# An encoder layer on eight cores: w_ada as the stationary operand behind x, angle steps inside the down products, x back in 16 spaced pieces, and two buffers instead of three for probabilities

### Which function is being tuned?

```python
# x (8, 2048, 1024) f32; one layer; D_FF = 2816; matmul inputs are bf16 except those of adaLN and the norms
mod = (silu(c) @ w_ada + b_ada)                 # w_ada (1024, 9*1024) f32: shift, scale, gate of 3 sub-layers
h = rmsnorm(x, norm_ffn1) * (1 + sc1) + sh1
x = x + 0.5 * g1 * ((silu(h @ w1) * (h @ w3)) @ w2)
h = rmsnorm(x, norm_mix) * (1 + sc2) + sh2
x = x + g2 * token_mixing(h, positions, ...)    # differential attention and retention, gated and merged
h = rmsnorm(x, norm_ffn2) * (1 + sc3) + sh3
x = x + 0.5 * g3 * ((silu(h @ w1) * (h @ w3)) @ w2)
# attention, per head: two score maps, p = softmax(q k^T / 8), (p0 - lam p1) @ v
# rotary and retention angles: positions * inv, brought into [-pi, pi], then sin and cos
```

### What was edited?

- The first half of x leads both queues, four tiles each on SyncE and ScalarE. The 16 tiles of w_ada follow on SyncE. Each is the stationary operand of 8 fp32 matmuls against one column of silu(c), added up in PSUM: 128 such matmuls instead of VectorE's 16 steps and 16 matmuls.
- VectorE writes x times 1/rms for the first half into the room of the second half of x, all 16 tiles of it, with no wait for w_ada; scale and shift are then shared, even tiles on ScalarE and odd ones on VectorE. The second half of x is fetched tile by tile as these are used, and its squares begin at up step 12, not 4. Silu's table is loaded again before the scale and shift.
- Later w_ada terms sit at other places of the feed-forward layer (VectorE still does them).
- The angle steps are packed into down steps 0 to 5, the sines follow in down step 6, and GpSimd's last two tables wait for the norm of the mixer's groups 0 and 1 and their spill.
- The kept x comes back in 16 pieces, each released by a unit of the merge.
- Two buffers hold probabilities, so exponential J waits for the products with V of step J-2.

```diff
     ADP = [view(88 * K + i * 4 * K, F32, [1024]) for i in range(11)]
     ADP += [view(156 * K + i * 4 * K, F32, [1024]) for i in range(5)]
-    ACCA = [view(194 * K + i * 4 * K, F32, [1024]) for i in range(2)]
+    ACCA = view(194 * K, F32, [1024])
...
     WSA = view(194 * K, BF16, [NCH, 512]); WSB = view(132 * K, BF16, [NCH, 512]); WSC = view(202 * K, BF16, [NCH, 256])
-    PT = [view(146 * K + i * 2 * K, BF16, [2, 2, 256]) for i in range(3)]
+    PT = [view(146 * K + i * 2 * K, BF16, [2, 2, 256]) for i in range(2)]
     o = 128 * K + 256
...
+    def x_load(eng, c):
+        eng.dma_start(out=X1[:, 0:2, c, :], in_=x_v[:, c, 0:1024].rearrange("p (g s) -> p g s", g=2)).then_inc(
+            XL[0][c].sem, XL[0][c].up('in', 16))
...
     def sp_prologue(sp):
         sp.dma_start(out=PA, in_=pa_d).then_inc(PAL.sem, PAL.up('all', 16))
+        for c in range(0, NCH, 2):
+            x_load(sp, c)
...
                     WAL[g][k].sem, WAL[g][k].up('in', 16))
+        sp.wait_ge(ADA.sem, ADA.at(1))
+        sp_ada_load(sp, 2, 0)
+        sp_ada_load(sp, 2, 1)
         for c in range(NCH):
+            for g in range(2):
+                mod_wait(sp, g, c)
             sp.dma_start(out=X1[:, 2:4, c, :], in_=x_v[:, c, 1024:2048].rearrange("p (g s) -> p g s", g=2)).then_inc(
                 XL[1][c].sem, XL[1][c].up('in', 16))
         sp.dma_start(out=PB, in_=pb_d).then_inc(PBL.sem, PBL.up('all', 16))
...
         sp.dma_start(out=POSI, in_=pos_d).then_inc(POL.sem, POL.up('all', 16))
     def act_x_loads(act):
-        for c in range(NCH):
-            act.dma_start(out=X1[:, 0:2, c, :], in_=x_v[:, c, 0:1024].rearrange("p (g s) -> p g s", g=2)).then_inc(
-                XL[0][c].sem, XL[0][c].up('in', 16))
+        for c in range(1, NCH, 2):
...
     def act_prologue(act):
         act.wait_ge(PAL.sem, PAL.at('all'))
         act.activation(out=SC, in_=CT, func=AF.Silu).then_inc(SIC.sem, SIC.up('silu'))
...
-        else:
-            i = g * NCH + k
-            dve.wait_ge(WSTL[i % 2].sem, WSTL[i % 2].at((g, k)))
...
-            src = ADS[i % 2]
+        i = g * NCH + k
+        src, acc = ADS[i % 2], ACCA
+        dve.wait_ge(WSTL[i % 2].sem, WSTL[i % 2].at((g, k)))
         if k == 0:
-            if g == 0:
-                dve.wait_ge(SIC.sem, SIC.at('silu'))
-            if g >= 2:
-                dve.wait_ge(ADA.sem, ADA.at(0 if g == 2 else g - 1))
+            dve.wait_ge(ADA.sem, ADA.at(0 if g == 2 else g - 1))
             dve.tensor_scalar(out=acc, in0=src, scalar1=SC[:, 0:1], scalar2=None, op0=ALU.mult).then_inc(
                 ADV.sem, ADV.up((g, k)))
         else:
...
         return ps(5, 0, 8) if g == 1 else ps(7, 0, 8)
+    def pe_ada_direct(pe, g, k):
+        if g == 0 and k == 0:
+            pe.wait_ge(SIC.sem, SIC.at('silu'))
+        pe.wait_ge(WAL[g][k].sem, WAL[g][k].at('in'))
+        for j in range(8):
+            mm = pe.matmul(ada_ps(g)[:, j:j + 1], lhsT=ADP[g * NCH + k][:, j * 128:(j + 1) * 128], rhs=SC[:, k:k + 1],
+                           start=(k == 0 and j == 0), stop=(k == NCH - 1), skip_group_check=True)
+        if k == NCH - 1:
+            mm.then_inc(ADA.sem, ADA.up(g))
     def pe_ada(pe, g):
...
                               scalar2=None, op0=ALU.mult).then_inc(MODS.sem, MODS.up(('hg', n)))
-    ADA_PLACES = ([(0, 'u', i) for i in range(2 * NFC) if i % 2 or i == 38]
-                  + [(0, 'd', i) for i in range(0, 2 * NCH, 2)]
-                  + [(1, 'u', i) for i in range(2 * NFC - 2) if i % 2 == 0 or i in (35, 37, 39, 41)])
+    ADA_PLACES = ([(0, 'u', i) for i in range(9, 2 * NFC) if i % 2 or i in (30, 38)]
+                  + [(0, 'd', i) for i in range(2 * NCH) if i % 2 == 0 or i == 7]
+                  + [(1, 'u', i) for i in range(2 * NFC - 2) if i % 2 == 0 or i > 30])
...
     def sp_ffn1(sp):
-        sp.wait_ge(ADA.sem, ADA.at(1))
-        sp_ada_load(sp, 2, 0)
-        sp_ada_load(sp, 2, 1)
         for tg in range(2):
...
             if not (n == 'm' and g >= 2):
                 dve.wait_ge(FAD.sem, FAD.at((n, g | 1, NCH - 1)))
+        if n == 0 and g < 2:
+            dve.tensor_tensor(out=X1[:, 2 + g, c, :], in0=xblk(n, g, c), in1=FRS[0][g], op=ALU.mult).then_inc(
+                NMU.sem, NMU.up((n, g, c)))
+            return
...
-        act.activation(out=dst, in_=FTM[scr(n)][c % 2], func=AF.Identity, scale=NA[:, k * 8 + c:k * 8 + c + 1],
+        src = X1[:, 2 + g, c, :] if n == 0 and g < 2 else FTM[scr(n)][c % 2]
+        act.activation(out=dst, in_=src, func=AF.Identity, scale=NA[:, k * 8 + c:k * 8 + c + 1],
                        bias=MOD[:, 3 * k * 8 + c:3 * k * 8 + c + 1]).then_inc(HTD.sem, HTD.up((n, g, c)))
+    def dve_modulate_first(dve, g, c):
+        dve.wait_ge(NMU.sem, NMU.at((0, g, c)))
+        dve.tensor_scalar(out=HTG[0][g][:, c, :], in0=X1[:, 2 + g, c, :], scalar1=NA[:, c:c + 1], scalar2=MOD[:, c:c + 1],
+                          op0=ALU.mult, op1=ALU.add).then_inc(HTV.sem, HTV.up((0, g, c)))
...
-                    pool.wait_ge(ADV.sem, ADV.at((1, NCH - 1)))
+                    pool.wait_ge(ADA.sem, ADA.at(1))
                 for a, b in ((0, 6), (6, 11), (11, 17), (17, 22)):
...
             for g in range(2):
-                pe_square_sum(pe, n, g)
-            pe_ada(pe, 0)
-            pe_ada(pe, 1)
+                for k in range(NCH):
+                    pe_ada_direct(pe, g, k)
+                    if g == 0 and k in (5, 7):
+                        pe_square_sum(pe, n, (k - 5) // 2)
         for tg in range(2):
             for m in range(2 * NFC):
...
                 for k in range(NCH):
-                    if m < 2:
+                    if m < 2 and n == 0 and tg == 0:
+                        mod_wait(pe, half, k)
...
                 act_rs(act, n, g)
+            act.activation(out=LTMP[:, 6:7], in_=CT[:, 0:1], func=AF.Silu).then_inc(SIC.sem, SIC.up('again'))
             act.wait_ge(MODS.sem, MODS.at(('na', n)))
             for g in range(2):
-                for c in range(NCH):
+                for c in range(0, NCH, 2):
                     act_modulate(act, n, g, c)
         for tg in range(2):
             nn, ng = (n, 2) if tg == 0 else ('m', 0)
...
                 f, half, q = m // 2, m % 2, m % 2
...
-                if extra and 4 <= m < 36 and m % 2 == 0:
-                    act_square(act, nn, ng + (m - 4) // 16, (m - 4) // 2 % NCH)
+                if extra and m0 <= m < m0 + 32 and m % 2 == 0:
+                    act_square(act, nn, ng + (m - m0) // 16, (m - m0) // 2 % NCH)
...
                             act_rs(act, 'm', i // NCH)
                         act_modulate(act, 'm', i // NCH, i % NCH)
                         act_square(act, 'm', 2 + half, d)
+                        if i == 6:
+                            act_tables(act)
...
         if n == 0:
             for g in range(2):
-                for c in range(NCH):
-                    dve_ada_term(dve, g, c)
-                    if c:
-                        dve_square_add(dve, n, g, c)
-            dve_mod(dve, 0)
-            dve_mod(dve, 1)
+                for c in range(1, NCH):
+                    dve_square_add(dve, n, g, c)
             for g in range(2):
                 for c in range(NCH):
                     dve_normed(dve, n, g, c)
+                dve_mod(dve, g)
+            dve.wait_ge(MODS.sem, MODS.at(('na', n)))
+            for g in range(2):
+                for c in range(1, NCH, 2):
+                    dve_modulate_first(dve, g, c)
...
                 op=ALU.mult), 'ang')
-        if i == 1:
+        if i == 0:
             after('ang')
             step(dve.tensor_scalar(out=RTI, in0=RTC, scalar1=1.0 / TWO_PI, scalar2=None, op0=ALU.mult), 'ki')
             after('ki')
             step(dve.tensor_copy(out=RTM, in_=RTI), 'kf')
-        if i == 2:
+        if i == 1:
             after('kf')
             step(dve.scalar_tensor_tensor(out=RTC, in0=RTM, scalar=-CW1, in1=RTC, op0=ALU.mult, op1=ALU.add), 'r1')
-        if i == 3:
+        if i == 1:
             after('r1')
             step(dve.scalar_tensor_tensor(out=RTC, in0=RTM, scalar=-CW2, in1=RTC, op0=ALU.mult, op1=ALU.add), 'r2')
-        for base, dst, shift, w in ((4, RTS, 0.0, 's'), (9, RTC, math.pi / 2, 'c')):
...
         gs = pb('gs').rearrange("p (q d) -> p q d", q=2).unsqueeze(1).broadcast_to([128, NT, 2, 64])
+        pool.wait_ge(NMU.sem, NMU.at(('m', 0, NCH - 1)))
+        pool.wait_ge(SPL[0].sem, SPL[0].at('out'))
         pool.tensor_tensor(out=TAC.rearrange("p n q h d -> p n (q h) d"),
                           in0=RTC[:, 0].unsqueeze(2).broadcast_to([128, NT, 4, 32]), in1=gc,
                           op=ALU.mult).then_inc(ROP.sem, ROP.up('tac'))
         pool.wait_ge(ROP.sem, ROP.at('sn0'))
+        pool.wait_ge(NMU.sem, NMU.at(('m', 1, NCH - 1)))
+        pool.wait_ge(SPL[1].sem, SPL[1].at('out'))
         pool.tensor_tensor(out=TAS.rearrange("p n q h d -> p n q (h d)"),
```

(61 more changed lines are left out.)

### What did one profiled run look like?

The page is one execution under the profiler, slowest core; times in us unless marked ns, Lnnn a source line. Parts: engine busy times, 40 slices in busy tenths (PEclk is TensorE's granted clock), DMA queues, the critical chain, the costliest instruction groups (busy, mean ns, idle before and its releaser), DMA issues.

```text
span 1748.5 us, 28582 instructions; the slowest of 8 cores (1738.7 to 1748.5 us)
## 1 busy us (share of the span) xinstructions
PE 1604.5 (92%) x9917; PEld 806.9 (46%) x10072; DVE 765.8 (44%) x1460; ACT 637.3 (36%) x973; POOL 267.2 (15%) x350
## 2 busy tenths in 40 slices
PE   0399999999999798999999889998999999999999
PEld 0244444444444354556555554443444444444444
DVE  2544434344446584655566785344532222222111
ACT  1432212222123666777766783213512221211100
POOL 0000101000101251101245452101100001000100
PEclk9999999999999998999999999999999999999999
DMA  9946758777929012000100226655264454744633
GB/s 256 239 111 145 164 143 174 167 149 148 189 62 161 17 25 37 2 2 2 26 2 9 35 34 130 112 103 114 37 109 72 73 91 92 143 73 76 111 70 94
DMA packets 60970, 166.20 MB, mean 95 GB/s; under 512 B 6560, under 2 KB 10784, under 8 KB 60832
## 3 DMA queue, kind: packets, MB, share of 16 engines
q0 software_dynamic: 34416, 92.32, 33.8%
q1 hardware_dynamic: 24240, 67.85, 12.3%
q10 hardware_dynamic: 2176, 4.19, 0.9%
HBM read 239.87 MB, written 16.78 MB: 147 GB/s over the span
## 4 chain that ended last, share of the span: by engine, by line
PE 81%; DMA 6%; issue 5%; DVE 4%; ACT 2%; POOL 1%; ACTq 1%; DVEq 0%; POOLq 0%; SPq 0%
PE pp L535 16%; PE pp L563 16%; PE pp L539 16%; PE pp L843 8%; PE pp L1080 6%; PE pp L1550 5%; PE pp L1051 4%; PE pp L1595 3%; DMA arena<-xT 2%; DMA arena<-w_ada 2%; PE pp L1573 1%; PE pp L1564 1%; PE pp L335 1%; PE pp L932 1%; DVE arena L466 1%
## 5 line engine op out<-in xcount | busy, mean ns | idle before, releaser
L535 PE MATMUL pp<-arena 128*128 128x512 bf16 x1379 | 335.7, 383 | 11.3 <-DVE arena L632 4.8
L539 PE MATMUL pp<-arena 128*128 128x512 bf16 x1379 | 333.0, 382 | 1.9 <-issue 0.4
L563 PE MATMUL pp<-arena 128*128 128x512 bf16 x1379 | 303.3, 379 | 1.5
L632 DVE TENSOR_TENSOR arena<-arena,pp 128x512 bf16<-128x512 f32 x176 | 120.9, 688 | 404.9 <-PE pp L539 384.8
L590 ACT ACTIVATE arena<-pp 128x512 f32<-128x512 f32 x176 | 105.0, 597 | 477.9 <-PE pp L535 464.3
L1061 ACT ACTIVATE arena<-pp 128x1024 bf16<-128x1024 f32 x256 | 250.5, 1022 | 70.7 <-PE pp L1051 69.3
L535 PEld LDWEIGHTS pp<-arena 128*128 128x128 bf16 x1408 | 138.4, 99 | 180.2 <-issue 19.1
L539 PEld LDWEIGHTS pp<-arena 128*128 128x128 bf16 x1408 | 138.7, 99 | 168.8 <-issue 5.2
L563 PEld LDWEIGHTS pp<-arena 128*128 128x128 bf16 x1408 | 137.8, 98 | 167.5 <-issue 2.9
L843 PE MATMUL pp<-arena 128*128 128x512 bf16 (+1 forms) x849 | 173.7, 352 | 18.2 <-ACT arena L861 7.9
L1080 PE MATMUL pp<-arena 128*128 128x129 bf16 x2048 | 160.8, 221 | 9.2 <-DVE arena L1101 9.2
(11 more groups left out here) (141 smaller groups left out, 1274.0 us busy)
## 6 DMA issues: line engine op xcount, KB each, us to landing
arena<-w_ada SPq DMA_DIRECT2D x72, 512.0 KB, 8.2
arena<-f1w POOLq DMA_DIRECT2D x44, 512.0 KB, 9.2
arena<-f2w POOLq DMA_DIRECT2D x44, 512.0 KB, 8.4
x_kept<-arena SPq DMA_DIRECT2D x32, 256.0 KB, 7.8
arena<-x_kept SPq DMA_DIRECT2D x16, 512.0 KB, 14.7
outT<-arena SPq DMA_DIRECT2D x16, 512.0 KB, 6.8
arena<-f1w POOLq DMA_DIRECT2D x16, 384.0 KB, 13.2
arena<-f2w POOLq DMA_DIRECT2D x16, 384.0 KB, 12.5
```

The source lines that it names most:

```text
L535: mm = pe.matmul(ps(2 * q), lhsT=W1s[n][j % 3][:, k, fl * 128:(fl + 1) * 128], rhs=HTG[n][half][:, k, :], start=(k == 0), stop=(k == NCH - 1))
L539: mm = pe.matmul(ps(2 * q + 1), lhsT=W3s[n][j % 3][:, k, fl * 128:(fl + 1) * 128], rhs=HTG[n][half][:, k, :], start=(k == 0), stop=(k == N ...
L563: mm = pe.matmul(ps(4 + half), lhsT=W2s[n][j % 2][:, f, dl * 128:(dl + 1) * 128], rhs=GT[n][:, f, half * 512:(half + 1) * 512], start=(f = ...
L632: dve.tensor_tensor(out=GT[n][:, f, half * 512:(half + 1) * 512], in0=SL[n][q], in1=ps(2 * q + 1), op=ALU.mult).then_inc(GLU.sem, GLU.up(( ...
```

### How fast was the old version?

| | |
|---|---|
| time, median of 3 runs | 1745.28 us (1743.85 to 1950.75) |
| the profiled execution | 1750.26 us; span of its slowest core 1748.5 us, of all cores 1738.7 to 1748.5 us |
| TensorE busy | 1604.5 us, 92% of the span |
| VectorE, ScalarE, GpSimd busy | 765.8, 637.3, 267.2 us |
| chain that ended last | TensorE 81%, DMA 6%, issue 5%, VectorE 4%, ScalarE 2% |
| granted TensorE clock per core | 0.989 to 0.994 |
| TensorE busy in the first 60 us / 60 to 90 us | 2.05 / 16.7 us |
| HBM in 0 to 30 / 30 to 60 / 60 to 75 us | 220 / 287 / 220 GB/s |
| DVE, ACT busy from 700 to 1260 us | 325.5, 332.7 of 560 us |

### Did it help?

The kernel now needs 2.3% more time.

| | before | changed |
|---|---|---|
| time, median | 1747.35 us (4 runs) | 1787.95 us (4 runs, 1783.51 to 1790.89) |
| ratio, 95% interval | | 1.0227 (1.0211 to 1.0244) |
| the profiled execution | 1750.26 us, slowest core 0: 1748.5 us | 1788.61 us, slowest core 4: 1787.1 us |
| third up step starts | 95.46 us | 100.15 us |
| first scores start | 659.3 us | 659.5 us |

Medians are over all runs, one of the four before being slow (1950.75 us); ratios and their intervals are from the fast runs alone.

A forecast was written before the change was run, and what follows sets the result against it. The prediction took TensorE to bound the kernel almost everywhere (92% busy), attention included. Its sum, 1745 + 52 - 5 - 4 - 0 to 25 with the first weighing more, gave about 1780 us, range 1744 to 1802.

The forecast's parts named there:

- The attention term, +52 us: In attention, two probability buffers make scores wait for exponentials: 34 + 11 + 18, less 10.7 us of existing waits, about +52.
- no gain at the lower level: In the prologue, held likelier: at TensorE's lower clock the w_ada sums end near 85 us, against 77.7 before; nothing gained.
- The gain of up to 25 us at the upper level: In the prologue, held less likely: with TensorE's clock up, DMA sets the pace and 25 us are gained.
- The start of the mixer: At the mixer's start most of a 6.66 us wait goes, about -5 net, as GpSimd's tables slow VectorE under down products.
- The return of x in spaced pieces: In the merge, spacing the return of x may save most of a 6.8 us wait for a branch weight, -4.

### Why the time came out slower, and what of the prediction held

**The main cause is the third probability buffer.** With two, exponential J+1 may start only when the products with V of step J-1 have read their buffer, and the scores of step J+3 wait for that exponential. In the changed kernel that round took 1.37 us (0.10 to start, 1.02 for the exponential, 0.25 to hand back). Before, TensorE needed 0.81 us between the same two points in a step without fill, the work that TensorE does beside scores and products. TensorE's waits for exponentials rose from 10.7 to 52.5 us, and attention from 391.9 to 434.8 us. With the third buffer put back alone, the changed kernel took 1743.05 us instead of 1787.95; with it taken from the kernel before, that took 1791.21 us instead of 1747.73. The two agree, and nothing else of the change is needed for the loss.

**Average load doesn't show it.** ScalarE was busy 286 of 391 us of attention in the changed kernel with the third buffer back, so its throughput was not short. When the products with V were issued ahead of the fill in seven of eight steps, still with two buffers, the waits fell to 30.0 us and the time to 1.0110 of the kernel before. It is slack that was taken away, not work that was added.

**The attention term, +52 us, was of the right kind and too large.** The prediction named this round of about 1.4 us against 0.81 us as the cost; the measured growth was 42.9 us. It counted the waits of TensorE for exponentials pass by pass and came to 34, 11 and 18 us for passes 0 to 15, 16 to 23 and 24 to 31, 63 in all before the 10.7 us of old waits were taken off; the trace has 32.0, 6.7 and 13.8, together 52.5. So the first part was nearly exact and the other two were some 4 us too high each. Why their waits were shorter than counted, no run shows. In the deduction of the old waits nothing was wrong: 52.5 less 10.7 is 41.8.

**The prologue: no gain at the lower level, and it was that level.** The prediction gave the w_ada sums an end at 85 us if TensorE's clock stayed at its lower level, with nothing gained or lost. They ended at 90.30 us, and the third up step started 4.7 us later than before. The step that missed is the arrival of the first w_ada tile: 32.14 us, not 26. The tile stands behind x's first half, of which ScalarE still waited for the seventh of eight tiles until 30.39 us; the core moved 207 GB/s in the first 30 us, where 220 had been taken. The eight cores differ here, from 27.0 to 32.7 us. The rest of that step held: 3.4 us a tile for sixteen tiles, and 9.85 us from the sums to the third up step, against "about 10". The gain of up to 25 us at the upper level, of which some 8 us were blended into the forecast, did not come. So the point of 1780 us is near for a reason that is partly luck: the prologue was put nearly 13 us too low (8 gained instead of 4.7 lost) and attention 9 us too high, and the two errors cancel in large part.

The Trainium skill, "TensorE: Matmul & The Clock Gate", section "What's actually happening", has the throttled clock as the default state and activity as what releases it. With twelve unneeded 512-column matmuls put ahead of the first tile, the trace agrees: the tile behind them took 1.84 us. Without them it does not, and the measurement decides: TensorE was busy from 32 to 90 us, nearly all of it with one-column fp32 matmuls, and the tiles took 3.4 us each to the end.

**The smaller terms.** The start of the mixer, where moving the angle steps and sines ahead was to save most of a wait of 6.66 us: -5 was given. The changed kernel is 6.1 us behind the one before at the mixer's first matmul and 0.2 us behind at the first scores, so 5.9 us came back, less 1.28 us of a new wait under the down products: -4.6. The fourth of GpSimd's tables still costs there: beside it one VectorE operation took 3.22 us instead of 0.69, and TensorE waited 3.12 us for it, where it had waited 0.98 us before. The return of x in spaced pieces: -4 was given; from the first merge matmul to the end it was 692.8 instead of 697.3 us, and the wait for a branch weight fell from 6.8 to 2.9 us. The two kernels with the old return have 697.3 and 696.4 us there and waits of 6.8 and 6.1 us, the five with the new one 688.5 to 692.8 us and waits of 0 to 2.9 us. That the return of x is the cause is argued from these rows; no run changed it alone.

The Trainium skill, "SBUF — State Buffer", section "Who interferes with whom", says that a VectorE instruction with two SBUF inputs contends with a GpSimd instruction that reads SBUF, as its second input comes through the read interface that the two share. The trace agrees: beside GpSimd's three table products (542.83 to 550.63 us) one VectorE product with both inputs in SBUF took 7.99 us, where the next such operation took 0.68 us.

**How the parts add up.** Prologue +4.7, down steps and mixer -4.5, attention +42.9, merge and second feed-forward layer -4.5: +38.6 us, the difference of the two spans. Without the buffer's share the change gains 4 to 5 us, as the changed kernel with three buffers shows (0.9977 of the kernel before, 0.9963 to 0.9991).

### What carries over to other kernels?

Where two engines hand buffers to each other in turn, compare the round trip (release, the slow engine's one instruction, hand-over) with what the fast engine does between the same two points, step by step and not on average; one buffer less can cost the difference in every step that has no other work in it. Here part of the loss came back by the order of work alone, with the products ahead of the fill in seven of eight steps (1772.18 instead of 1787.95 us). But look first at what else that order covers: the same move in every step added 42 us of waits for VectorE, which still had to read the finished sums, and the kernel took 1805.17 us. And a reduction moved to TensorE as one-column fp32 matmuls has to be priced at the clock that it gets: in this prologue 3.4 us for each 128x1024 tile (1.84 us at the upper level), against the 1.28 us that VectorE took.

### What was not expected of the hardware?

TensorE was busy without its clock rising. It did one-column fp32 matmuls from 32 to 90 us, with two pairs of 512-column fp32 matmuls among them, and each tile took the 3.4 us of the lower level. With twelve 512-column bf16 matmuls ahead of the first tile the clock was up, and it fell again by the third, with no idle time between (1.84, 2.82, 3.41 us for equal work), though four 512-column matmuls stood behind each tile.

A granted clock of 1.00 in the table by stretch does not mean, as was said ahead of the prediction, that no throttle cut in. The changed kernel's table reads 1.00 in every stretch up to 200 us,

```profile
75.00:90.00 15.00, 15.00 (x72) 15.00 (x72) 0.00 (x0) 0.00 (x0) 0.00 (x0) 1.00 0.00 0
```

while the w_ada tiles in it took the same 3.41 us as those under 0.50 in the kernel with the added wide matmuls, which puts them at the lower level, 1.2 GHz. The durations of equal instructions have to be read beside the column.
